# Modulation weights in pairs of 128 rows, the first projection's weights between them, and the normalisation shared by VectorE and GpSimd

**Profile.** How to read it: one execution, slowest core, us unless ns; L and a number is a source line. 1 busy time by engine, 2 the same in 40 slices (tenths; PEclk the granted TensorE clock), 3 DMA queues, 4 the chain that set the end, 5 groups by cost and what they waited for, 6 DMA issues and landing times.

```text
span 1279.6 us, 14405 instructions
## 1 busy us (share of the span) xinstructions
PE 1152.9 (90%) x5346; PEld 913.6 (71%) x5346; DVE 933.7 (73%) x970; ACT 685.5 (54%) x631; POOL 255.8 (20%) x185
## 2 busy tenths in 40 slices
PE   4899998999989887999969999999999999999940
PEld 1377765767456876788858888888888888888830
DVE  4847767332577866476669898888888888888838
ACT  3564554121222022233447778778787787777835
POOL 0000000000033420000011332333323333333100
PEclk9899998999999898999879999999999999999985
DMA  9703121333212002222499999999999999999637
GB/s 351 240 1 131 67 99 34 132 132 99 98 34 68 1 2 76 73 83 83 164 363 369 369 386 374 382 375 383 381 367 373 380 377 388 390 382 384 254 119 290
DMA packets 50807, 289.56 MB, mean 226 GB/s; under 512 B 11104, under 2 KB 11344, under 8 KB 38352
## 3 DMA queue, kind: packets, MB, share of 16 engines
q1 hardware_dynamic: 34864, 247.05, 50.5%
q0 software_dynamic: 14720, 37.77, 8.2%
q10 hardware_dynamic: 1184, 4.21, 0.8%
HBM read 280.57 MB, written 25.20 MB: 239 GB/s over the span
## 4 chain that ended last, share of the span: by engine, by line
PE 78%; DVE 12%; DMA 3%; ACT 3%; issue 2%; SPq 0%; POOL 0%; POOLq 0%; DVEq 0%; ACTq 0%
PE banks L1435 21%; PE banks L1437 20%; PE banks L1436 20%; PE banks L1548 4%; PE banks L1467 3%; PE banks L1705 2%; DVE buf L960 1%; PE banks L1414 1%; DMA buf<-in_consts 1%; PE banks L1625 1%; PE banks L1722 1%; DMA buf<-in_w_ada 1%; PE banks L1517 1%; DVE buf L1403 1%; PE banks L1524 1%
## 5 line engine op out<-in xcount | busy, mean ns | idle before, releaser
L1234 DVE TENSOR_TENSOR m_lo<-buf,w_hi 128x2048 fp32r<-128x2048 f32 x192 | 433.7, 2287 | 56.0 <-ACT w_hi L823 56.0
L823 ACT ACTIVATE w_hi<-buf 128x2048 fp32r<-128x2048 f32 x192 | 360.0, 1916 | 2.2 <-PE banks L1437 1.6
L1435 PE MATMUL banks<-w_hi,x_hi 128*128 128x512 f32 x512 | 203.4, 397 | 4.7 <-DVE x_lo L1324 4.7
L1437 PE MATMUL banks<-w_hi,x_lo 128*128 128x512 f32 x512 | 201.1, 393 | 0.0
L1436 PE MATMUL banks<-m_lo,x_hi 128*128 128x512 f32 x512 | 200.4, 391 | 0.0
L1435 PEld LDWEIGHTS banks<-w_hi,x_hi 128*128 128x128 f32 x512 | 97.3, 190 | 24.7 <-DVE x_lo L1324 5.3
L1437 PEld LDWEIGHTS banks<-w_hi,x_lo 128*128 128x128 f32 x512 | 96.7, 189 | 20.6
L1436 PEld LDWEIGHTS banks<-m_lo,x_hi 128*128 128x128 f32 x512 | 96.8, 189 | 19.5
L1435 PE MATMUL banks<-w_hi,g_hi 128*128 128x512 f32 x256 | 103.8, 406 | 1.9 <-DVE g_lo L1328 1.9
L1437 PE MATMUL banks<-h_hi,ring_lo 128*128 128x512 f32 x256 | 101.4, 396 | 0.0
L1437 PE MATMUL banks<-w_hi,g_lo 128*128 128x512 f32 x256 | 101.3, 396 | 0.0
(11 more groups left out here) (269 smaller groups left out, 2091.9 us busy)
## 6 DMA issues: line engine op xcount, KB each, us to landing
buf<-in_w SPq DMA_DIRECT2D x96, 2048.0 KB, 10.4
buf<-in_w_ada POOLq DMA_DIRECT2D x16, 1024.0 KB, 5.8
buf<-in_w_in SPq DMA_DIRECT2D x6, 2048.0 KB, 9.9
buf<-in_w_ada SPq DMA_DIRECT2D x4, 2048.0 KB, 20.9
buf<-y_rows SPq DMA_DIRECT2D x8, 1024.0 KB, 12.1
buf<-in_x_t SPq DMA_DIRECT2D x2, 2048.0 KB, 13.4
buf<-in_w_out SPq DMA_DIRECT2D x2, 2048.0 KB, 8.8
buf<-in_x SPq DMA_DIRECT2D x8, 512.0 KB, 3.3
```

The source lines that it names most:

```text
L823: act.activation(w_hi[:, buf, :], m_raw[s][:, r, :], ACT.Copy).then_inc(hi_ready, 1)
L1234: dve.tensor_tensor(m_lo[s][:, r, :], m_raw[s][:, r, :], as32(w_hi[:, buf, :]), ALU.subtract).then_inc(lo_ready, 1)
L1435: mm(out_, xh, wh, start=first_, stop=False)
L1437: return mm(out_, xl, wh, start=False, stop=last_)
```

**Old kernel.**

| what | value |
|---|---|
| median of 3 runs | 1283.23 us |
| the profiled execution: time, span | 1281.4 us, 1279.6 us |
| PE, DVE, ACT, POOL busy | 1152.9 (90%), 933.7 (73%), 685.5 (54%), 255.8 (20%) us |
| mean granted TensorE clock | 0.952 |
| chain that ended last | PE 78%, DVE 12%, DMA 3%, ACT 3% |
| 18.50 to 35.30 us: PE, DVE, ACT busy; DMA | 16.80, 10.78, 6.34 us; 387 GB/s |
| 35.30 to 53.90 us: PE, DVE, ACT busy; DMA | 17.51, 16.69, 7.47 us; 344 GB/s |
| 53.90 to 58.00 us: PE busy, granted clock | 0.34 us, 0.61 |
| 58.00 to 75.00 us: PE busy, granted clock | 17.00 us, 0.89 |
| a GpSimd multiply, 128x1024 fp32 | 2.35 us |

**Task.**

```python
mod = jax.nn.silu(c) @ w_ada[l] + b_ada[l]                 # w_ada: 1024 x 6144
sh1, sc1, gt1, sh2, sc2, gt2 = [m[:, None, :] for m in jnp.split(mod, 6, axis=-1)]
h = rmsnorm(x, g_pre_mix[l]) * (1.0 + sc1) + sh1           # all of it before the projection
proj = h @ w_in[l]                                         # w_in: 1024 x 3072
q, fz, iv, gz, xr, yr = jnp.split(proj, [...], axis=-1)
# then: HGRN2 heads and RG-LRU, output projection, residual,
#       and a mixture of 32 SwiGLU experts, top 2 of 8 in the top group
```

**Change tried.** The four early loads of w_ada take, each, 2 x 128 rows (two k) of all 2048 early columns, where they took all 1024 rows of 512 columns. The first "xr" weights are issued after the first of the four, where they came after the fourth. The sums on VectorE run over 1024 columns, two k for each load, and the row's matmuls go by the same loads. VectorE inverts rbc after the first pair's sums; tiles 0 to 3 are multiplied on VectorE, between the sums and two of the "xr" splits, and tiles 4 to 7 on GpSimd. GpSimd's first load of later w_ada columns is issued when the fourth early load has landed.

```diff
-    early = [region3(kb, KD, HALF) for kb in (64, 80, 128, 144)]
+    early = [region3(kb, 2, 2 * D) for kb in (64, 128, 144, 160)]
-    acc_early = region3(108, 2, HALF)
+    acc_early = region(108, D)
 # sync engine
+            first_weights = lambda n: win_v[:, :, PIECE_COL[PIECES[n]]:PIECE_COL[PIECES[n]] + HALF]
             for n in range(4):
-                sp.dma_start(early[n], ada_v[:, :, n * HALF:(n + 1) * HALF]).then_inc(ld_early[n], 16)
-            for n in range(2):
-                c = PIECE_COL[PIECES[n]]
-                sp.dma_start(ring[n], win_v[:, :, c:c + HALF]).then_inc(ld_ring[n], 16)
+                sp.dma_start(early[n], ada_v[:, 2 * n:2 * n + 2, 0:2 * D]).then_inc(ld_early[n], 16)
+                if n == 0:
+                    sp.dma_start(ring[0], first_weights(0)).then_inc(ld_ring[0], 16)
+            sp.dma_start(ring[1], first_weights(1)).then_inc(ld_ring[1], 16)
 # GpSimd
+            for k in range(4, KD):
+                pool.wait_ge(xs_ready, 1)
+                pool.tensor_tensor(hT[:, k, :], hT[:, k, :], rbc, ALU.mult).then_inc(pool_early, 1)
+            pool.wait_ge(ld_early[3], 16)
             for u in range(16):
 # ScalarE
+            for r in range(4):
+                split_high("xr", r)
             for n in range(2):
                 act.wait_ge(erow_mm, n + 1)
                 act.activation(early_row[0:1, n * HALF:(n + 1) * HALF], ps[0:1, 3 + n, :], ACT.Copy).then_inc(erow_ready, 1)
-                if n == 0:
-                    for r in range(4):
-                        split_high("xr", r)
 # VectorE
-            for n in range(2):
-                dve.wait_ge(ld_early[n], 16)
-                ada_acc(acc_early[:, n, :], early[n], n)
+            early_rows(0)
             dve.wait_ge(rms_ready, 1)
             link(dve.reciprocal(rbc, rbc))
-            for k in range(KD):
-                dve.tensor_tensor(hT[:, k, :], hT[:, k, :], rbc, ALU.mult).then_inc(xs_ready, 1)
+            normed(0)
+            early_rows(1)
+            split_low("xr", 0)
+            normed(1)
+            early_rows(2)
+            split_low("xr", 1)
+            normed(2)
+            early_rows(3)
+            normed(3)
             dve.wait_ge(modc_ready, 4)
 # TensorE
+            for n in range(4):
+                pe.wait_ge(ld_early[n], 16)
+                for kk in range(2):
+                    k = 2 * n + kk
+                    for half in range(2):
+                        ins = mm(ps[0:1, 3 + half, :], cs[:, k:k + 1], early[n][:, kk, D + half * HALF:D + (half + 1) * HALF], start=k == 0, stop=k == KD - 1)
+                        if k == KD - 1:
+                            ins.then_inc(erow_mm, 1)
+            pe.wait_ge(acc_ready, 2)
             for n in range(2):
-                pe.wait_ge(acc_ready, n + 1)
                 for j in range(4):
-                    ins = mm(ps[:, 2, 4 * n + j:4 * n + j + 1], acc_early[:, n, j * P:(j + 1) * P], ones[:, 0:1], start=True, stop=True)
+                    o = (4 * n + j) * P
+                    ins = mm(ps[:, 2, 4 * n + j:4 * n + j + 1], acc_early[:, o:o + P], ones[:, 0:1], start=True, stop=True)
                 ins.then_inc(modc_ready, 1)
-                pe.wait_ge(ld_early[2 + n], 16)
-                for k in range(KD):
-                    ins = mm(ps[0:1, 3 + n, :], cs[:, k:k + 1], early[2 + n][:, k, :], start=k == 0, stop=k == KD - 1)
-                ins.then_inc(erow_mm, 1)
```

More of the change, by code:

```diff
@@ L334, in build @@
     ld_g = [sem(f"ld_gather{i}") for i in range(2)]
-    (bd_zero, cs_ready, sq_ready, sq_summed, rms_ready, xs_ready, acc_ready, modc_ready, a1_ready, h_ready,
+    (pool_early, cs_ready, sq_ready, sq_summed, rms_ready, xs_ready, acc_ready, modc_ready, a1_ready, h_ready,
      proj_done, evac_done, conv_done, gate_mm, gates_ready, sqrt_in, sqrt_out, scan_done, gmul_done, rgsq_ready,
@@ L342, in build @@
      lbin_ready, lbexp_ready) = (sem(n) for n in
-        ("bd_zero cs_ready sq_ready sq_summed rms_ready xs_ready acc_ready modc_ready a1_ready h_ready "
+        ("pool_early cs_ready sq_ready sq_summed rms_ready xs_ready acc_ready modc_ready a1_ready h_ready "
          "proj_done evac_done conv_done gate_mm gates_ready sqrt_in sqrt_out scan_done gmul_done rgsq_ready "
@@ L439, in _ @@
             sp.dma_start(con, consts).then_inc(ld_con, 16)
+            first_weights = lambda n: win_v[:, :, PIECE_COL[PIECES[n]]:PIECE_COL[PIECES[n]] + HALF]
             for n in range(4):
-                sp.dma_start(early[n], ada_v[:, :, n * HALF:(n + 1) * HALF]).then_inc(ld_early[n], 16)
-            for n in range(2):
-                c = PIECE_COL[PIECES[n]]
-                sp.dma_start(ring[n], win_v[:, :, c:c + HALF]).then_inc(ld_ring[n], 16)
-            sp.wait_ge(bd_zero, 1)
+                sp.dma_start(early[n], ada_v[:, 2 * n:2 * n + 2, 0:2 * D]).then_inc(ld_early[n], 16)
+                if n == 0:
+                    sp.dma_start(ring[0], first_weights(0)).then_inc(ld_ring[0], 16)
+            sp.dma_start(ring[1], first_weights(1)).then_inc(ld_ring[1], 16)
+            sp.wait_ge(pool_early, 1)
             for g, w in enumerate((w_r, w_i)):
@@ L542, in _ @@
             link(pool.memset(eps, EPS))
-            pool.memset(bd.rearrange("p g c j -> p (g c j)"), 0.0).then_inc(bd_zero, 1)
+            pool.memset(bd.rearrange("p g c j -> p (g c j)"), 0.0).then_inc(pool_early, 1)
+            for k in range(4, KD):
+                pool.wait_ge(xs_ready, 1)
+                pool.tensor_tensor(hT[:, k, :], hT[:, k, :], rbc, ALU.mult).then_inc(pool_early, 1)
+            pool.wait_ge(ld_early[3], 16)
             for u in range(16):
@@ L643, in split_high @@
                     act.wait_ge(ld_ring[n % 2], 16 * (n // 2 + 1))
-                    if name == "xr":
-                        act.wait_ge(acc_ready, 2)
-                    elif name == "q":
+                    if name == "q":
                         act.wait_ge(proj_done, GROUPS[("yr", CT - 1, 1)] + 1)
@@ L656, in _ @@
                 act.activation(early_row[0:1, n * HALF:(n + 1) * HALF], ps[0:1, 3 + n, :], ACT.Copy).then_inc(erow_ready, 1)
-                if n == 0:
-                    for r in range(4):
-                        split_high("xr", r)
             act.wait_ge(a1_ready, 1)
             for k in range(KD):
-                act.wait_ge(xs_ready, KD)
+                if k < 4:
+                    act.wait_ge(xs_ready, k + 1)
+                else:
+                    act.wait_ge(pool_early, 5)
+                    act.wait_ge(xs_ready, 4)
                 act.activation(h_full(k), hT[:, k, :], ACT.Identity, bias=SH1[:, k:k + 1], scale=A1[:, k:k + 1]).then_inc(h_ready, 1)
@@ L965, in _, with split_low @@
             dve.wait_ge(cs_ready, 1)
-            for n in range(2):
+            def early_rows(n):
                 dve.wait_ge(ld_early[n], 16)
-                ada_acc(acc_early[:, n, :], early[n], n)
+                for kk in range(2):
+                    k = 2 * n + kk
+                    if k == 0:
+                        link(dve.tensor_scalar(acc_early, early[n][:, kk, 0:D], cs[:, k:k + 1], None, ALU.mult))
+                        continue
+                    ins = dve.scalar_tensor_tensor(acc_early, early[n][:, kk, 0:D], cs[:, k:k + 1], acc_early, ALU.mult, ALU.add)
+                    if k < KD - 1:
+                        link(ins)
+                    else:
+                        ins.then_inc(acc_ready, 2)
+            def normed(k):
+                dve.tensor_tensor(hT[:, k, :], hT[:, k, :], rbc, ALU.mult).then_inc(xs_ready, 1)
+            def split_low(name, r):
+                n = SPLIT.index(name)
+                dve.wait_ge(whi_ready, 4 * n + r + 1)
+                dve.tensor_tensor(ring_lo[:, KD * (n % 2) + 2 * r:KD * (n % 2) + 2 * r + 2, :], ring[n % 2][:, 2 * r:2 * r + 2, :],
+                                  win_hi[name][:, 2 * r:2 * r + 2, :].bitcast(F32), ALU.subtract).then_inc(wlo_ready, 1)
+            early_rows(0)
             dve.wait_ge(rms_ready, 1)
             link(dve.reciprocal(rbc, rbc))
-            for k in range(KD):
-                dve.tensor_tensor(hT[:, k, :], hT[:, k, :], rbc, ALU.mult).then_inc(xs_ready, 1)
+            normed(0)
[7 more added lines that the diff above has]
+            normed(3)
             dve.wait_ge(modc_ready, 4)
@@ L991, in state_chain @@
                 ins.then_inc(st_ready, 1)
[L993 to L997, removed]
             for k in range(KD):
-                if k % 2 == 0:
-                    split_low("xr", k // 2)
+                if k in (1, 3):
+                    split_low("xr", 2 + k // 2)
                 dve.wait_ge(hhi_ready, k + 1)
```

**Forecast.** Until the first projection, one chain (constants, squares, root, VectorE's reciprocal and multiplies) bounds the opening; then TensorE. Net 9.0 behind the root less 2.7 in front is 6.3, plus 0.5 for clock: 1283.2 + 6.8 = 1290.0 us, range 1285.5 to 1293.5.

**After the run.** New time over old: 1.0135, so slower.

The changed kernel takes 1299.88 us (median of 4 runs, 1298.12 to 1300.28), against 1282.51 us for the kernel before in the same comparison: 1.0135 times as long, 95% interval 1.0119 to 1.0151, or 17.4 us slower. The span of the profiled execution went from 1279.6 to 1298.5 us, the mean granted TensorE clock from 0.952 to 0.944.

What follows compares the result with a forecast made beforehand.

Steps and rivals of the forecast that it cites:

- The front gives back 2.7 us: Opening: GpSimd's first w_ada load, now late, frees the DMA, so constants and root come about 2.7 us earlier.
- Six sums behind the root cost 8.3 us: VectorE behind the reciprocal: six sums of 1024 columns, estimated at 1.38 us each, 8.3 us in all.
- Four multiplies moved to GpSimd run beside it and are needed late: Opening, behind the root: GpSimd's four multiplies run beside VectorE's chain and are needed late; no time charged.
- Twice 1.0 and 1.9 us: TensorE after the last sum: column matmuls take twice 1.0 us, the row's transposition 1.9 us.
- 0.5 us for the clock: TensorE, after its longer pause, may stay at its lower clock somewhat longer, perhaps 0.5 us.
- The shift reaches the end: Projections and all behind them are TensorE's chain, so the opening's delay carries through: 1283.2 + 6.8 us.
- 9.0 us more than before: From the root through the final VectorE steps: 25.1 us where before it was 16.1, net 9.0 us.

**Why the prediction was wrong.**

The forecast was right in direction (slower) and in place (the opening, between the root and A1), but 1290.0 us with a range to 1293.5 fell short of 1299.88. The main cause of the measured outcome is that VectorE and GpSimd blocked each other: with the four multiplies put back on VectorE the kernel took 1288.9 us, 11.0 us less than the changed one. What is left of the 17.4 us, some 6, is the net of a gain of about 4 at the front and a loss from six sums, and the small matmuls after them, behind the root.

- **The front gives back 2.7 us: right in kind, too small.** GpSimd's early load no longer shares the DMA with x and the constants. The constants landed 2.6 us earlier (15.9 us, before 18.5), the 32 matmuls that sum the squares took 15.7 us and not 16.8, and the reciprocal began 3.6 us earlier (34.20, before 37.78). The kernel before with the late load alone also began it 3.6 us earlier, and took 1278.73 us in all, 4.0 less.
- **Six sums behind the root cost 8.3 us: right in kind.** The wide sum took 1.21 to 1.30 us by itself where 1.38 was estimated, so about 7.8 us for six. With four of the sums moved ahead of the reciprocal and two right behind it, and the "xr" weights loaded last, the kernel that had all its multiplies on VectorE went from 1288.9 us (beside 1282.77 for the kernel before) to 1282.52 (beside 1281.78).
- **"Four multiplies moved to GpSimd run beside it and are needed late": this step failed.** They were needed late, but did not run beside. Between 43 and 56 us two sums, a split and a multiply took 3.26, 3.29, 3.25 and 3.28 us, where 1.30, 1.29, 1.22 and 1.14 is their length apart from it: 13.1 against 5.0, or 8.1 us on the chain. Started after the last sum instead, GpSimd's multiplies left VectorE alone and the kernel took 1290.24 us. The Trainium skill, "SBUF — State Buffer", section "Who interferes with whom", says that a VectorE instruction with two SBUF inputs contends with a GpSimd instruction that reads SBUF. The same page of the Trainium skill, section "Summary: rules for kernel authors", says that in this case the one that is issued second blocks fully until the first has finished. The traces agree: one VectorE and one GpSimd instruction, 1.2 and 2.3 us long by themselves, came every 3.3 us, nearly the sum of the two, both engines shown busy throughout; and with GpSimd's multiplies put behind the sums, the one that began while a VectorE multiply ran took 3.25 us and the three others 2.33 to 2.35. All of VectorE's long instructions here have two inputs in SBUF; the reciprocal, with one, had no GpSimd work beside it, so it tests nothing.
- **"Twice 1.0 and 1.9 us" for the small matmuls: mis-sized.** They took 7.1 us. They had been priced from rows in which they followed dense matmuls at a granted clock of 1.00. Now they wait for the last sum, and come after a pause of 17 us at 0.50, the lower of the two levels. The forecast's 0.5 us for the clock was put on the projections, where it wasn't lost (the first matmuls stayed at the lower clock for 3.3 us, before for 3.8). The Trainium skill, "TensorE: Matmul & The Clock Gate", section "What's actually happening", has the clock at half after an idle time and at full once TensorE has been busy; the rows agree as to the pause. By rows at either level the small matmuls cost 3.2 us more here (7.1 less 0.95, 1.05 and 1.94). A kernel that filled the pause with matmuls that serve nothing won back only 0.8 us of it: the granted clock fell again while the small matmuls ran (0.67 over the first sixteen, 0.50 over the rest).
- **The shift reaches the end: right.** A1 came 16.3 us later and the kernel ended 17.4 us later. With the multiplies on VectorE the two are 8.7 and 6.1 us, with the late load alone -3.6 and -4.0.

The sum with the measured terms: from the start of the reciprocal to the first step of A1, 9.0 us more than before were forecast; this, plus 8.1 for the blocking, 3.2 for the small matmuls, less 0.5 for cheaper sums, is 19.8; measured 19.9 (35.6 less 15.7). Less 3.6 at the front, 16.3. Between the step to A1 and the end the shift changes by 0.4 to 2.6 us, up in the changed kernel and down in the others. That is no more than the spread of runs: thirteen of the kernel before lie between 1278.45 and 1284.87 us, and in the changed kernel as in the five others that were run the shift of A1 lies within the 95% interval of the difference in time. Whether some of it has a cause stays open.

**What to carry to other kernels.**

Before moving elementwise work to GpSimd, look at what VectorE does at that time: in this kernel, where VectorE's instructions and GpSimd's both read two operands from SBUF, they took turns, and the engine on the chain waited for the slower one. Ask of each piece put behind a late event (here the root) whether it could have run in a wait ahead of it. And price a small matmul at the clock of the place where it will stand, not of the one where it stood.

**What the runs showed of the hardware.**

- VectorE and GpSimd went in step, an instruction each: 3.25 to 3.29 us for each of four VectorE instructions, 3.3 us for each of four GpSimd multiplies; the profile counted the blocked time as busy, and listed no wait. Only the length of one instruction told of it.
- A GpSimd multiply of 128x1024 took 2.35 us in the kernel before, 2.33 to 2.35 us in the opening with no VectorE work of that size beside it, and 3.25 us when it began 0.2 us behind a VectorE multiply; a VectorE step of 8 columns with both inputs in SBUF took 0.54 us beside it, not 0.17, while two with one operand in PSUM kept 0.16 and 0.17.
- Sixteen small matmuls right behind dense ones took 1.95 us and the next sixteen 3.14; behind fillers that had held the clock at 1.00, with a pause of 1.6 us, 2.74 and then 3.57 us. In both the granted clock fell from 1.00 to 0.50 while TensorE was issuing them back to back.
- One load of 1 MB on GpSimd's queue, issued at 1.8 us, held up the constants on the other queue: with this load alone put off they landed at 15.4 us, in place of 18.5, though the load itself was not needed before the projections.
